# Even layer: the norm's factor moved behind the input projection, operands made from x times the norm's weight, squares summed by GpSimd

**Trace summary.** One profiled execution on the slowest core, in us unless ns is written; L12 is line 12 of the kernel. 1 busy time (PEld: TensorE's weight loads), 2 busy tenths in 40 slices (PEclk: granted clock), 3 DMA queues, 4 the chain that ended last, 5 costly groups with the idle time before them and its releaser, 6 DMA issues. The chain is left out here.

```text
span 3259.0 us, 43739 instructions
## 1 busy us (share of the span) xinstructions
PE 3125.0 (96%) x16354; PEld 2595.3 (80%) x16354; DVE 1627.5 (50%) x2383; ACT 1413.4 (43%) x2387; POOL 1611.9 (49%) x1040
## 2 busy tenths in 40 slices
PE   6989999889899989999998999999999999999999
PEld 4777887766788868888887788888888888888887
DVE  5366623845799786523523644444444444334622
ACT  5156323714678643333301555455445445333311
POOL 2331332042222259877533656556556556788732
PEclk8999999999999999999998999999999999999999
DMA  8230213173999942221521111111111111222321
GB/s 295 56 86 27 56 33 95 34 267 126 352 395 400 338 153 88 78 84 58 191 78 60 39 56 43 53 48 47 51 46 53 46 49 49 81 75 65 133 90 71
DMA packets 321458, 362.42 MB, mean 111 GB/s; under 512 B 28663, under 2 KB 288667, under 8 KB 314980
## 3 DMA queue, kind: packets, MB, share of 16 engines
q1 hardware_dynamic: 309774, 319.74, 29.2%
q0 software_dynamic: 4896, 16.78, 2.0%
q10 hardware_dynamic: 6582, 23.13, 1.7%
HBM read 297.48 MB, written 58.72 MB: 109 GB/s over the span
## 5 line engine op out<-in xcount | busy, mean ns | idle before, releaser
L2990 POOL TENSOR_TENSOR odd_quarter_lo<-odd_w_sums,odd_quarter_hi 128x512 fp32r<-128x512 f32 x220 | 311.4, 1421 | 204.7 <-ACT odd_quarter_hi L2985 202.9
L2990 POOL TENSOR_TENSOR odd_quarter_lo<-odd_raw,odd_quarter_hi 128x512 fp32r<-128x512 f32 x165 | 220.2, 1334 | 225.3 <-ACT odd_quarter_hi L2985 220.2
L3079 PE MATMUL odd_z<-odd_t_hi,odd_quarter_hi 128*128 128x512 f32 x780 | 324.8, 416 | 4.2 <-ACT dil_set L3047 2.9
L3079 PE MATMUL first_z<-odd_t_hi,odd_quarter_hi 128*128 128x512 f32 x760 | 316.1, 416 | 0.0
L3081 PE MATMUL odd_z<-odd_t_hi,odd_quarter_lo 128*128 128x512 f32 x780 | 306.1, 392 | 0.0
L3080 PE MATMUL odd_z<-odd_t_lo,odd_quarter_hi 128*128 128x512 f32 x780 | 304.6, 390 | 0.0
L3081 PE MATMUL first_z<-odd_t_hi,odd_quarter_lo 128*128 128x512 f32 x760 | 297.6, 392 | 0.0
L3080 PE MATMUL first_z<-odd_t_lo,odd_quarter_hi 128*128 128x512 f32 x760 | 296.2, 390 | 0.0
L2985 ACT CAST odd_quarter_hi<-odd_w_sums 128x512 fp32r<-128x512 f32 x220 | 137.6, 625 | 232.2 <-PE first_z L3081 115.7
L275 POOL TENSOR_TENSOR w_hi<-w_raw,zero_col 128x1024 fp32r<-128x1024 f32 x25 | 49.7, 1989 | 286.8 <-DMA w_raw<-in_w_in 98.0
L4639 DVE SCALAR_TENSOR_TENSOR dil_biased<-const,odd_aux 128x128 f32<-128x128 f32 (+1 forms) x192 | 78.1, 407 | 198.3 <-PE odd_aux L4165 125.9
(11 more groups left out here) (723 smaller groups left out, 8360.2 us busy)
## 6 DMA issues: line engine op xcount, KB each, us to landing
odd_raw<-in_odd_w_in SPq DMA_DIRECT2D x224, 256.0 KB, 3.4
raw_gate<-in_w_gate SPq DMA_DIRECT2D x16, 2048.0 KB, 15.8
raw_up<-in_w_up SPq DMA_DIRECT2D x16, 2048.0 KB, 15.8
raw_down<-in_w_down SPq DMA_DIRECT2D x16, 2048.0 KB, 15.7
even_raw<-in_even_w_in SPq DMA_DIRECT2D x64, 256.0 KB, 3.3
start_w_mod<-in_w_mod SPq DMA_DIRECT2D x11, 1024.0 KB, 10.8
w_raw<-in_w_in SPq DMA_DIRECT2D x16, 512.0 KB, 3.9
mix_w_early<-in_w_mod SPq DMA_DIRECT2D x8, 1024.0 KB, 12.2
```

Of the source, the lines that this page charges most:

```text
L2990: pool.tensor_tensor(self.w_lo[:, n % self.SLOTS], self.source(m, i), self.w_hi[:, n % self.SLOTS].bitcast(F32), ALU.subtract).then_inc(se ...
L3079: pe.matmul(to, self.w_hi[:, slot, kt], t_hi[:, kt], start=(begins and kt == 0), stop=False, skip_group_check=True)
```

**Starting point.**

| | us |
|---|---|
| median of 3 runs | 3267.12 (3261.36 to 3269.52) |
| the profiled execution, its own time | 3260.8 |
| its span in the trace | 3259.0 |
| PE busy | 3125.0 (96%) |
| DVE, POOL, ACT busy | 1627.5, 1611.9, 1413.4 |
| granted PE clock, mean | 0.983 |

**Task.**

```
y = x * rsqrt(mean(x*x, channels) + eps) * g          # rmsnorm_2, weight g
a, gate_a, v, gate_b, u = split(y @ w_in)             # 1024 -> 5 x 1024 columns
pooled = trailing_mean(a, 2|4|8|16 tokens) - a        # four groups of channels
left   = (pooled @ pool_w) * pool_scale * silu(gate_a)
right  = u * (tril(ws) v + bs) * silu(gate_b)         # within chunks of 128 tokens
x      = x + concat(left, right) @ w_out
```

**Change tried.** The factor r is no longer in the operands. B operands are x · g, made on ACT (hi) and by DVE (lo) straight from `even_xt`, in 4 pieces of 128x512 each; pair 0 no longer waits for the norm. T sums are made from x · g likewise, T2 and T3 in 4 pieces, T1's lo part too. The squares of the groups 1 to 3 are added over channel tiles by POOL (`total`: 1024, 512 and 256 elements per partition), group 0's stay with PE; all are summed with the squares as stationary operand and a moving column of ones. `spread_out` runs once, within pair 1. DVE now scales the projections: a (`whole`), both gates ahead of their silu (`scale_gate`), g_cm once more after it (`scale_silu`, which takes the place of scaling u), and v as it is taken from PSUM. Cut to its core:

```diff
@@ SP @@
-                    for g in range(1, GROUPS):
-                    ...
-                    load(0)
+                    load_rows(1)
+                    quarters.plain_load(sp, first_pair, 0)
+                    quarters.plain_load(sp, first_pair, 1)
+                    load_rows(2)
+                    load_rows(3)
+                    quarters.plain_load(sp, first_pair, 2)
+                    quarters.plain_load(sp, first_pair, 3)
...
-                    sp.wait_ge(x_stored, 16 * GROUPS)
-                    sp.wait_ge(scaled_done, GROUPS)
-                    for m in range(1, PAIRS):
+                    for g in range(3):
+                        store_x(g)
+                    load(1)
+                    store_x(3)
+                    for m in range(2, PAIRS):
@@ POOL @@
+                    def total(g):
+                        squares = sq_of[g]
+                        pool.wait_ge(sq_done, g + 1)
+                        pool.tensor_tensor(squares[:, 0:4], squares[:, 0:4], squares[:, 4:8], ALU.add).then_inc(halved, 1)
+                        pool.wait_ge(halved, 2 * g - 1)
+                        pool.tensor_tensor(squares[:, 0:2], squares[:, 0:2], squares[:, 2:4], ALU.add).then_inc(halved, 1)
+                        pool.wait_ge(halved, 2 * g)
+                        pool.tensor_tensor(totals[g - 1][:], squares[:, 0], squares[:, 1], ALU.add).then_inc(totalled, 1)
+                    quarters.plain_lo(pool, 0)
+                    quarters.plain_lo(pool, 1)
+                    total(1)
+                    quarters.plain_lo(pool, 2)
+                    quarters.plain_lo(pool, 3)
...
+                    total(2)
+                    total(3)
@@ PE @@
+                        parts = [totals[g - 1][:]] if g else [sq_of[0][:, kt, :] for kt in range(KT)]
+                        for a in range(2):
+                            for kt, part in enumerate(parts):
+                                ins = pe.matmul(norm_sums[:, 2 * g + a:2 * g + a + 1], part[:, a * P:(a + 1) * P], ones[:, 0:1],
...
+                    turn_rows(0)
+                    turn_rows(1)
+                    sum_up(0)
+                    turn_rows(2)
+                    plain(0)
+                    plain(1)
+                    turn_rows(3)
+                    sum_up(1)
+                    plain(2)
+                    plain(3)
+                    sum_up(2)
+                    pe.wait_ge(added, KT * GROUPS)
+                    plain(4)
+                    plain(5)
+                    sum_up(3)
...
+                    plain(6)
+                    plain(7)
+                    for i in range(7):
+                        multiply(1, i)
+                        if i == 1:
+                            spread_out()
+                    pe.matmul(aux[:, 0, :], ones[0:1, :], bias[:].rearrange("p g t -> p (g t)"), start=True, stop=True).then_inc(bias_spread, 1)
@@ ACT @@
+                    token_hi(T3_SUM)
+                    act.wait_ge(summed, GROUPS)
+                    act.activation(root[:], norm_sums, ACT.Sqrt, scale=1.0 / D, bias=eps_col[:, 0:1]).then_inc(root_done, 1)
+                    quarters.plain_copy(act, 0, banks, targets(0))
+                    quarters.plain_copy(act, 1, banks, targets(0))
+                    quarters.hi(act, 7)
+                    quarters.hi(act, 8)
+                    act.wait_ge(t_added, 4)
+                    token_hi(T4_SUM)
                     quarters.hi(act, 9)
                     quarters.plain_copy(act, 2, banks, targets(0))
...
+                        if m == 1:
+                            act.wait_ge(spread_done, 1)
+                            act.wait_ge(t_added, 4)
+                            act.copy(spread[:], acc[:].rearrange("p b n -> p (b n)")).then_inc(spread_kept, 1)
@@ DVE @@
+                    add(0)
+                    add(1)
+                    b_lo(B11)
+                    dve.wait_ge(turned, 3 * KT // 2)
+                    b_lo(B21)
                     add(2)
+                    add(3)
+                    b_lo(B12)
+                    b_lo(B22)
...
+                    def scale_gate(m, to):
+                        quarters.wait_pair(dve, m)
+                        dve.tensor_tensor(to[:], to[:], spread_of_two, ALU.mult).then_inc(gate_scaled, 1)
...
                         if part == 0:
                             quarters.wait_pair(dve, 2 * g)
+                            dve.wait_ge(spread_kept, 1)
+                            whole = a_pad[g % 2][:, :, PAD:]
+                            step(dve.tensor_tensor(whole, whole, spread_of_two, ALU.mult))
...
+                    def scale_silu(j):
+                        dve.wait_ge(spat_silu, j + 1)
+                        dve.tensor_tensor(g_cm[:], g_cm[:], spread_of_two, ALU.mult).then_inc(silu_scaled, 1)
```

More of the change, by code:

```diff
@@ L165, in __init__ @@
         free = sorted(nc.free_semaphores)
[L166 to L167 removed]
+        self.kept, free = free[:11], free[11:]
+        self.sets = [free[:-70], free[-70:]]
         self.used = []
@@ L3131, in phase_even @@
             token_at, PLACE = top - 7 * KT * HALF * 4, 2 * KT * HALF * 2
-            place_of = {B11: 6, B21: 2, B12: 3, B22: 4, T1_SUM: 5, T2_SUM: 0, T3_SUM: 1}
+            place_of = {B11: 6, B21: 2, B12: 3, B22: 4, T1_SUM: 5, T2_SUM: 1, T3_SUM: 0}
             even_tokens, even_sums = [], []
@@ L3168, in phase_even @@
             ws_low = ws_mem("spat_ws_low", [P, G, CHUNK])
+            totals = [ws_mem(f"even_total{g}", [P, T]) for g in range(1, GROUPS)]
+            sq_first = Arena(nc, a_at[1])("even_sq_first", [P, KT, T])
+            sq_second = Arena(nc, a_at[0])("even_sq_second", [P, KT, T])
+            sq_of = [sq_first, sq_first, sq_second, sq_first]
+            scaled = Arena(nc, sums_at)("even_scaled", [P, KT // 2, SEQ])
+            assert last_fold_at == a_at[0] and ws_mem.at <= y_at and sums_at + KT // 2 * SEQ * 4 <= silu_at
             v_cm = Arena(nc, a_at[0])("spat_v_cm", [P, 2, SEQ])
@@ L3285, in phase_even, with b_tile @@
                 z = [first_z, second_z]
-                norm_sums = aux[:, 0, :]
-                spread = [acc[:, u, 0:T] for u in range(2)]
+                norm_sums = aux[:, 0, 0:BLOCKS]
                 def turn_of(kt):
-                    return z[kt // 4][:, kt % 4 // 2, kt % 2 * T:(kt % 2 + 1) * T]
+                    return (second_z, acc)[kt // 4][:, kt % 4 // 2, kt % 2 * T:(kt % 2 + 1) * T]
+                def b_tile(i, kt):
+                    k = kt + (KT // 2 if i in (B21, B22) else 0)
+                    return even_xt[:, k, T1 if i in (B11, B21) else T2], gain(k)
                 @block.sync
@@ L3675, in token_sum, with b_lo @@
-                    def token_sum(i, a, b):
-                        dve.tensor_tensor(even_sums[i][:], a, b, ALU.subtract).then_inc(t_added, 1)
-                    def token_lo(i, raw, count):
+                    def b_lo(i):
+                        first = 4 * (B11, B21, B12, B22).index(i)
+                        for kt in range(KT // 2):
+                            dve.wait_ge(b_hi_done, first + kt + 1)
+                            x, weight = b_tile(i, kt)
+                            t_hi, t_lo = even_tokens[i]
+                            ins = dve.scalar_tensor_tensor(out=t_lo[:, kt], in0=x, scalar=weight, in1=t_hi[:, kt].bitcast(F32), op0=ALU.mult, op1=ALU.subtract)
+                        ins.then_inc(t_lo_done, 1)
@@ L3708, in _ @@
-                    step(dve.memset(a_pad[0][:, :, 0:PAD], 0.0))
-                    step.wait()
-                    dve.sem_inc(pads_clear, 1)
-                    token_lo(T1_SUM, even_sums[T1_SUM][:], 5)
+                    dve.wait_ge(scaled_done, 2)
+                    step.wait()
+                    for i, source in ((T2_SUM, even_sums[T1_SUM][:]), (T3_SUM, x12)):
+                        for kt in range(KT // 2):
+                            ins = dve.scalar_tensor_tensor(out=even_sums[i][:, kt], in0=source[:, kt], scalar=minus_gain[:, kt:kt + 1], in1=b22[:, kt],
+                                                           op0=ALU.mult, op1=ALU.add)
+                        ins.then_inc(t_added, 1)
```

252 lines of the change are left out of this document (115 added, 137 removed).

**Outcome.** About level: a run takes 0.34% more time than it did.

The changed kernel takes 3275.07 us (median of six runs, 3273.14 to 3281.84); the kernel before takes 3264.78 beside it (six runs, 3261.36 to 3269.52). The ratio is 1.0034, 95% interval 1.0024 to 1.0044: the change costs some 11 us. The profiled execution has a span of 3274.1 and an own time of 3275.95, against 3259.0 and 3260.8 before.

The account below looks back on a forecast made before the run. PE, busy 96%, was taken as the bound, so only its start or idle time counts. Terms -5 + 4.4 + 6.3 + 1.7 + 0.5 = +7.9 us gave 3268.7, or 3275 on the median; range 3258 to 3291.

Parts of the forecast that it names:

- the spatial pairs: Spatial pairs: added scaling hidden while POOL keeps its 6 us spare; only the last triple costs, +0.5 us.
- The head: Up to pair 1's start: DVE's chain to T3, held up by POOL's totals, ends earlier; taken as -5 us.
- Pair 1: In pair 1: factor spreads 1.7, bias spread 1.1, PE's wait at product 6 2.2, less an old 0.6; +4.4 us.
- Pairs 2 to 8: Other pool pairs: PE waits longer for POOL's lo parts, 1.3, 2.2 and 2.8 us in pairs 4, 6, 8; +6.3.
- either limit: Pool pairs: PE held by POOL's lo parts or by DVE's joins, the latter 1.8 and 3.0 us, inside the same sums.
- Clock: Behind PE's waits in pairs 2, 4 and 6: one loss of three at 1.2 GHz, +1.7 us, 0 to 5.
- the third rival: The rival called "The clock decides": low clock follows PE waits of about 1.8 us on; +15 us, chance 20%.
- DVE unhindered: Head and pool pairs: DVE keeps its turn against POOL, so T3 is early; -11 us, 3256, chance 16%.
- The lead absorbs it: Pool pairs: head as summed, but POOL's turns in heavy pairs cost nothing more; -1 us, 3266, chance 18%.
- The clock decides: Pair 1 +1.7 us at low clock, and 1.7 each at pairs 2, 4, 6 and pair 7's stall; +15, 3282, 20%.
- The sums of squares hold pair 0: Pair 0: PE's sums wait for POOL totals of 9 us each, pair 1 starts as before; +13 us, 3280, 6%.

Follow-up runs that it names:

- e1: The changed kernel without the four multiplications of a by the spread factor; 3267.03 us, ratio 1.0006 to the kernel before.
- e8: The kernel before with one added VectorE pass over a in each heavy pair, a maximum with itself; 3271.84 us, ratio 1.0025 to the kernel before.
- e9: The changed kernel with the spread factor read from PSUM instead of SBUF in the pool pairs' eight passes; 3264.07 us, ratio 1.0001 to the kernel before.
- e3: The changed kernel with one short GpSimd addition instead of three for each total of squares; 3271.09 us, ratio 1.0014 to the kernel before.
- e5: The changed kernel with all squares summed by PE, 32 records a group, and none by POOL; 3266.49 us, ratio 1.0006 to the kernel before.
- e7: The kernel before with only the changed kernel's split of the semaphores; 3266.60 us, ratio 1.0009 to the kernel before.

**Why the prediction was right, and where it missed.**

The time forecast was 3275 and 3275.07 was measured, inside the range; but 2.3 of that agreement is luck, since the kernel before came to 3264.78 over six runs and not 3267.1. As a difference the forecast was +7.9, the measurement +11. By the forecast's own bound of 0.3% it was to be no change, and at 1.0034 (1.0024 to 1.0044) it is, if anything, just beyond it. Slower had 41%, the same 46.

**The mechanism held.** What bounds the kernel was read rightly: PE's time is the same, the loss is its waits behind DVE and POOL in the pool pairs, none stand in the spatial pairs, and e1, e8 and e9 show the passes over a to be the cause and their meetings with POOL to be what makes them dear. One reading had no basis where it was taken: the adds of the earlier trace rows keep their 0.41 us with POOL idle beside them (its first work in the head is at 1160 us), so they say nothing of an operand in PSUM; e9 does. And not every pooling instruction shows the surplus, as the least of the eight in the earlier trace rows is 1209. `whole` took 2.4 to 3.0, for the 3.3 said.

**The head missed.** -5 was said, -0.3 came. The working gave -3.4 and the text took -5, between bounds of -14 and +1; that last step had no row behind it, and 1.6 of the miss is its own. The other 3.1 is the chain to T3. By the distance from the folding, on the scale of before: b_lo of B21 starts at 1158.3 and not 1156.5 (+1.8), a place that lay between 1156.0 and 1162.9 in the four executions of this head; the six bodies of 2048 elements take 29.2 (6.57, 13.75, 3.37, 2.74, 2.73 in the DVE timeline) where 14.1 + 12.8 = 26.9 was said (+2.3), and the two turns of additions take 0.3 less than 6.6. T3 is ready at 1193.6, not at 1190. From T3 to pair 1 it took 8.5, for 8.9, but this agreement is luck: PE waited for POOL's lo part, which began behind ACT's rounding of T3, its root, two copies and one weight, and took 3.29 beside DVE, and not for the ACT copy behind T4's rounding. The mis-sized term is the pieces' meetings with POOL's totals: 12.8 was said, 15.1 measured, since pieces were held in all three totals and in pair 1's own sums, as the working had it, and the first turn met POOL's plain lo parts besides. e3 and e5 bear this out: without the totals the way from b_lo(B21) to pair 1 is 6.8 and 2.8 shorter. The -0.3 itself is one execution's against one other's; the means of the four and of the three are 64.9 and 65.2, with a scatter of 6.5, so the runs say that the head won little or nothing, and no more.

**Pair 1** came to +4.0 for +4.4. The stall at product 6 was 1.68 (2.2 said), the bias 1.12 (1.1), the spreads 1.03 (1.7 said; 0.215 each was read from a group of two, where a group of eight takes 0.13 each, as the 1.09 of the earlier trace rows has it), and 0.6 of an old wait went; the last 0.8 is clock, 4.3 us at the low level in the pair for 2.8 before, which the prediction had put under its own heading.

**Pairs 2 to 8** came to +6.9, for +6.3 and +1.7 of clock, 8.0 in all. Pair 4 waits 0.87 more for POOL (1.3 said), pair 6 1.88 for 0.65, with 0.76 at a join in pair 5. In pair 7 the text said that either limit gives the same, up to 3.0 for the join; 2.90 came, at the join, and pair 8's wait for POOL, 1.80 before, is gone, as POOL caught up while PE stood there: the text had placed the wait at pair 8. The two limits don't add, as was said. The idle times listed and the clock make 5.7 of the 6.9; the other 1.2 is not traced.

**Clock:** behind 1.88 and 2.90 it fell for 3.4 us, 1.7 each, and behind 0.76, 0.87 and 1.68 it didn't. Against one such loss before, that is +1.7 in these pairs, and +0.8 in pair 1: +2.5 for +1.7. That the clock falls from waits of about 1.8 on, as the third rival has it, does not hold: it stayed at the full level behind 1.91 in e1 and behind the same 2.90 in e8 (PEclk 1.00 from 1330 to 1370 and from 1345 to 1370). Whether one or two of the waits would bring a loss could not be known from the rows.

**The rivals.** "DVE unhindered" falls: the pieces of b_lo took 1631 ns, where pieces without POOL beside them took 746. "The lead absorbs it" falls: the waits behind pair 1's start grew from 3.1 to 8.0. "The clock decides" is half true: three stretches at the low level are there, but the gap of 9.8 ahead of pair 1 cost 0.8 more, not 1.7, and the total is 4 below its +15. "The sums of squares hold pair 0" falls: the gap of 9.8 shows PE to have been early.

**Left open:** whether a part of the difference stands before the even layer. The folding's last record starts at 1138.1, 1138.0 and 1141.2 in before, e7 and e8, and between 1139.5 and 1145.9 in the eleven kernels with the change's buffer places. No run has these places alone, and e7's interval includes both nothing and 6. Left open is also why the clock stayed low through group 0's squares in four of these eleven.

**What to carry to other kernels.**

Ahead of giving DVE another pass, look at what each of its operands lies in and at what POOL does meanwhile: a pass with two SBUF operands costs its own surplus, POOL's, and whatever join stands behind it in DVE's order, and one operand in PSUM took all of the first two away. Don't cut such an operation into short pieces beside a busy POOL, and don't take work off an engine that will then wait: e5 gave PE 9 us of sums back and the kernel became 9 us faster, give or take 4.5. And before a stretch of two profiles is compared, look at how far it scatters between kernels that are alike in it: the head did by 6.5 us, its part from `b_lo(B21)` on by 0.6. Put the joins that release PE's banks ahead of DVE's other steps.

**What the runs showed of the hardware.**

The length of an instruction hardly matters to what a meeting costs: sixteen pieces of 128x512 lost 14 us beside POOL's additions (1631 against 746 ns each), four of 128x2048 lost 3.3 (3110 against 2285). The same multiplication with its factor in PSUM took 2275 to 2290 ns in all the runs that had it, and a POOL instruction that ran within it its plain 1.29 us (e9).

How long PE stayed at 1.2 GHz behind an idle gap did not follow the gap. Behind 3.4 idle, pair 1 was back at 2.4 after about 2.8 us in the kernel before and after 6.0 in e7, whose head is the same. Behind longer gaps it was 3.0 (8.5 idle, e1), 3.8 (10.0, e3), 4.3 (9.8, changed) and 6.0 (8.7, e9). Within the pool pairs, 1.88 and 2.90 idle were followed by 3.4 us at 1.2 GHz in the changed kernel; 1.91 in e1 and 2.90 in e8 were not.
